# Hybrid attention and mixture-of-experts layer, one core: the twelve least loaded experts computed in three units of four instead of four pairs and one unit of four

## The chip, the cores and the metric

The kernel runs on one core of one Trainium2 chip. The metric is the device time of one execution in microseconds (us), the median over the runs; lower is better.

## What the reference computes

One decoder layer on 512 tokens of width 1024: a mixing sub-layer (sparse attention and retention) and then a channel sub-layer, a mixture of experts. The change touches only the second, whose core is this:

```
weights = g_top * e_top / sum(e_top)          # top-1 of 4 groups, then top-2 of 8 experts
for e in range(32):                           # D_MODEL 1024, D_EXPERT 256, all float32
    hid = silu(t @ w_gate_exp[e]) * (t @ w_up_exp[e])
    y = y + combine[:, e:e+1] * (hid @ w_down_exp[e])
h_res = h_res + gate2 * rms_norm(y)
```

Each token goes to two experts, so there are 1024 (token, expert) rows in all. Each expert has 1 MB gate, 1 MB up and 1 MB down weights (1 MB is 1024 KB here), 96 MB for the 32.

## The kernel before, in words

The mixing sub-layer is unrolled ahead. In the expert stage the 32 experts stand in *places*: experts 0 to 5 in places 0 to 5, and the others behind them, ordered by how many rows they got, most first. With the reference's inputs places 6 to 9 have 88, 77, 70 and 62 rows, places 10 to 17 have 58 down to 37, places 18 and 19 have 28 and 26, places 20 to 23 have 25, 25, 24 and 21, places 24 to 27 have 17, 17, 17 and 15, and places 28 to 31 have 13, 8, 3 and 1.

A *unit* is one tile of 128 rows, and `UNITS` (L52) says which places share it. A single expert has all 128 rows, two share it with 64 each, four with 32 each. In before there are 17 units: 0 to 2 are pairs (places 0 to 5), 3 to 6 pairs (10 to 17), 7 to 10 single experts (6 to 9), 11 to 15 pairs (18 to 27), 16 the last four. What does not fit goes to overflow tiles behind the units; with these loads there are none, in either kernel. The units' order, flattened, is `ORDER`, and `POS` is a place's number in it (from place 18 on the number is the same, but for the middle two of a unit of four, which are swapped).

What a unit does, all engines in step:

- GpSimd gathers its 128 token rows (`gather`, L2146; a row that nobody fills is not fetched). TensorE transposes them (`turn_x`, L1104), ScalarE copies them out.
- TensorE multiplies with gate and up (`gate_up`, L1131): 8 steps over the width, in each a 512-column matmul per expert, on that expert's 64 or 32 output rows. ScalarE and VectorE make the swish product.
- TensorE transposes the product (`turn_hid`, L1141) and multiplies with down (`down`, L1192). ScalarE and VectorE weigh the rows, GpSimd scatters them (`scatter`, L2158) to the rows of a (token, choice) table in memory. The last unit's rows are not scattered but added by a matmul (L1237).

TensorE's order is written out: gate_up(u+1), turn_hid(u), turn_x(u+2), down(u), and so on. The last unit is apart: it is loaded in halves (`HALVED`), and between them run filler matmuls (`stream`, L978).

The weights come by SyncE's queue, in a written order too. There are seven buffers for gate and up, six for down, taken in turn by POS. A load waits until the unit that used the buffer before it is through: `GU_FREED` is that unit's gate_up, `DOWN_FREED` that unit's down, seven and six positions back.

```
for u in range(DOWN_SLOTS // 2, HALVED):            # L760
    for place in UNITS[u]:
        if place in GU_FREED and place not in SOON:
            sp.wait_ge(gu_mm, GU_FREED[place])
            load_gate_up(sp, name(place), GU_SLOT[place], gu_in[GU_SLOT[place]])
    down_weights(u - 1)
down_weights(HALVED - 1)                            # L766; then the last unit in halves, L767 to L776
```

SyncE executes this in order: a load that waits holds up all that stand behind it. Behind the last unit's halves stand the reads of the (token, choice) table (L788), and from these VectorE and ScalarE make the output.

Before the units the routing (`routing`, on VectorE) computes places, the tile and row of each (token, expert) pair, and the small tables from which TensorE makes the index lists (L1072). `link` makes VectorE wait for the operation just issued before it goes on.

Of the kernel before, what the change touches and what calls it, by code (L numbers as in the profile page):

```python
# [30 lines left out]
NE = NG * EPG  # L31
# [7 lines left out]
MAGIC = 1.5 * 2.0 ** 23  # L39

TWO_PI = (6.28125, 0.0019350051879882812, 3.019916050268e-07)
HALF = P // 2
# [5 lines left out]
NEARLY = FIRST_UNITS * 2  # L48
AHEAD = 8
PAIRED = FIXED + WIDE  # L50
FOUR = NE - 4
UNITS = ([(p, p + 1) for p in range(0, FIXED, 2)] + [(p, p + 1) for p in range(PAIRED, PAIRED + AHEAD, 2)]  # L52
         + [(p,) for p in range(FIXED, PAIRED)] + [(p, p + 1) for p in range(PAIRED + AHEAD, FOUR, 2)]
         + [(FOUR, FOUR + 2, FOUR + 1, FOUR + 3)])
NU = len(UNITS)
ORDER = [p for places in UNITS for p in places]
POS = {p: n for n, p in enumerate(ORDER)}
# [21 lines left out]
ALU = mybir.AluOpType  # L79
# [199 lines left out]
def build(nc, t, out):  # L279
# [3 lines left out]
    with ExitStack() as ctx:  # L283
# [346 lines left out]
        def spare(at, n):  # L630

            return retbuf[:, 2048 + at:2048 + at + n]
# [11 lines left out]
        KEY, PLACE, STEP, FIRST = (sinT[:, i * NE:(i + 1) * NE] for i in range(4))  # L644
        LATE, BIG, SHIFT, OV, BINC, BEX = (spare(i * NE, NE) for i in range(6))
        FOURTH, FAR = spare(6 * NE, NE), spare(7 * NE, NE)
# [856 lines left out]
        def _(dve):  # L1503
            v = nc.vector
            chained = [0]

            def link(ins):

                chained[0] += 1
                ins.then_inc(v_chain, 1)  # L1510
                dve.wait_ge(v_chain, chained[0])
# [159 lines left out]
            def routing():  # L1671
# [4 lines left out]
                def flat(x):  # L1676
# [9 lines left out]
                                            in0=OTHER.unsqueeze(3).to_broadcast([P, NB, NG, EPG]), scalar=NEG,  # L1686
                                            in1=LG[:, :, NG:].rearrange("p b (g e) -> p b g e", g=NG), op0=ALU.mult,
                                            op1=ALU.add))
# [4 lines left out]
                for b in range(NB):  # L1693
# [15 lines left out]
                                            in1=cst[:, C_FIX:C_FIX + NEARLY].unsqueeze(1).to_broadcast([P, NB, NEARLY]),  # L1709
                                            op0=ALU.mult, op1=ALU.add))  # L1710
                link(v.scalar_tensor_tensor(out=EARLY_AT, in0=RANK[:, :, 0:NEARLY], scalar=float(HALF), in1=RANK_AT,
                                            op0=ALU.is_lt, op1=ALU.mult))
# [8 lines left out]
                                            op1=ALU.add))  # L1721
# [3 lines left out]
                for j in range(2):  # L1725
# [6 lines left out]
                                            op1=ALU.add))  # L1732
# [15 lines left out]
                for i in range(NE // 8):  # L1748
                    link(v.max(SORTED[:, 8 * i:8 * i + 8], KEY))
                    if i < NE // 8 - 1:  # L1750
# [5 lines left out]
                                            op1=ALU.subtract))  # L1756
# [15 lines left out]
                                            op1=ALU.mult))  # L1772
                v.tensor_tensor(FIRST, FIRST, LATE, ALU.add)
                link(v.scalar_tensor_tensor(out=SHIFT, in0=PLACE, scalar=float(AHEAD - FIXED), in1=BIG, op0=ALU.add,
                                            op1=ALU.mult))
                link(v.scalar_tensor_tensor(out=FIRST, in0=FIRST, scalar=1.0, in1=PLACE, op0=ALU.add, op1=ALU.add))
                v.tensor_scalar(STEP, BIG, -1.0, 2.0, ALU.mult, ALU.add)
                v.tensor_scalar(FOURTH, PLACE, float(FOUR), float(HALF), ALU.is_ge, ALU.mult)
                link(v.tensor_tensor(FIRST, FIRST, SHIFT, ALU.add))
                v.tensor_scalar(SHIFT, FIRST, 0.5, -0.75, ALU.mult, ALU.add)  # L1780
                link(v.tensor_tensor(OV, CNT, STEP, ALU.mult))
                v.scalar_tensor_tensor(out=FAR, in0=PLACE, scalar=float(FOUR + 2), in1=FOURTH, op0=ALU.is_ge,
                                       op1=ALU.mult)
                link(v.tensor_tensor(OV, OV, FOURTH, ALU.add))
                v.tensor_scalar(SHIFT, SHIFT, MAGIC, None, ALU.add)
                link(v.tensor_scalar(OV, OV, float(P), 0.0, ALU.subtract, ALU.max))
                v.tensor_scalar(SHIFT, SHIFT, MAGIC, None, ALU.subtract)
                link(v.tensor_scalar(OV, OV, 1.0 / P, (HALF - 0.5) / P, ALU.mult, ALU.add))
                v.scalar_tensor_tensor(out=FIRST, in0=SHIFT, scalar=float(P - 2), in1=FIRST, op0=ALU.mult, op1=ALU.add)
                link(v.tensor_scalar(OV, OV, MAGIC, None, ALU.add))  # L1790
                v.tensor_tensor(FIRST, FIRST, FAR, ALU.subtract)
                link(v.tensor_scalar(OV, OV, MAGIC, None, ALU.subtract))
                v.tensor_tensor(FIRST, FIRST, FOURTH, ALU.subtract)
                link(v.tensor_tensor_scan(BINC, ones[:, 0:NE], OV, 0.0, ALU.mult, ALU.add))
# [7 lines left out]
                                            in1=SHIFT.unsqueeze(1).to_broadcast([P, NB, NE]), op0=ALU.is_ge, op1=ALU.mult))  # L1802
# [36 lines left out]
            for s in steps:  # L1839
# [13 lines left out]
                elif s[0] == "idx":  # L1853
# [7 lines left out]
                    else:  # L1861
                        relay(v.scalar_tensor_tensor(out=m, in0=r, scalar=wi[:, b, h:h + 1], in1=m, op0=ALU.mult,  # L1862
                                                     op1=ALU.add), relu_used, i + 1)
# [71 lines left out]
                elif s[0] == "MOD":  # L1935
# [6 lines left out]
                    for n in range(2):  # L1942
# [6 lines left out]
                        elif m == 4:  # L1949
                            ins = v.scalar_tensor_tensor(out=S2[:, c], in0=o, scalar=1.0, in1=S2[:, c], op0=ALU.add,  # L1950
                                                         op1=ALU.mult)
                        ins.then_inc(mod_ready, 1)
                elif s[0] == "OUT":
                    shift_router()
                    for b in range(NB):
                        w = plan.bank[("wout", b)] * 512
                        dve.wait_ge(rooted, b + 2)
                        link(v.reciprocal(ssm[:, b:b + 1], rm[:, b:b + 1]))
                        if b == 0:
                            dve.wait_ge(mod_ready, 6)  # L1960
                            dve.wait_ge(x_in, 16)
                        relay(v.scalar_tensor_tensor(out=MIXN[b % 2], in0=psum[:, w:w + D], scalar=ssm[:, b:b + 1],
                                                     in1=G1, op0=ALU.mult, op1=ALU.mult), mix_n, b + 1)
                        v.tensor_tensor(x3[:, b, :], x3[:, b, :], MIXN[b % 2], ALU.add).then_inc(res_ready, 1)
                        if b == NB - 2:
                            logits(b - 2)
                        elif b == NB - 1:
                            logits(b - 2)
                            logits(b - 1)
                        dve.wait_ge(res_sq, b + 1)  # L1970
                        link(v.reciprocal(ss2[:, b:b + 1], r2[:, b:b + 1]))
                        if b >= 1:
                            dve.wait_ge(h2_out[(b - 1) % 2], 16 * ((b - 1) // 2 + 1))
                        link(v.scalar_tensor_tensor(out=H2, in0=x3[:, b, :], scalar=ss2[:, b:b + 1],
                                                    in1=S2, op0=ALU.mult, op1=ALU.mult))
                        v.tensor_tensor(H2, H2, T2, ALU.add).then_inc(h2_ready, 1)
                    routing()
# [115 lines left out]
            for c in HALVES:  # L2093
                v.scalar_tensor_tensor(out=last[:, 1, c], in0=last[:, 1, c], scalar=yss[:, b:b + 1], in1=x3[:, b, c],
                                       op0=ALU.mult, op1=ALU.add).then_inc(o_add, 1)
# [130 lines left out]
```

## Time and profile before

| what | value |
|---|---|
| median of 3 runs | 667.65 us (667.1 to 668.76) |
| the profiled execution: time, span | 668.33 us, 666.4 us |
| mean granted TensorE clock | 0.977 |
| busy: TensorE (PE), VectorE (DVE), ScalarE (ACT), GpSimd (POOL) | 626.2, 375.0, 206.1, 101.8 us |
| DMA over the span | 174.70 MB, mean 262 GB/s |

The span runs from the program's first instruction to its last; the execution's time has 1.9 us more around it. All times below are in us from the span's start. The expert stage begins at about 417 and ends with the span. A busy share is an average over stages, so the rows below are read by stretch.

### The profile page before, as it was taken

What the parts mean: (1) busy time and instruction counts of PE and PEld (TensorE: products, weight loads), DVE (VectorE), ACT (ScalarE), POOL (GpSimd) and SP (SyncE); (2) the same over time, 40 slices, a digit from 0 to 9 for tenths busy, and PEclk for the clock granted to TensorE, in tenths of its full rate; (3) what the DMA queues carried; (4) which work ended last, traced back from release to release, by engine and by line L of the source; (5) the groups of instructions that cost most, each with busy time, mean ns of one, the idle gap of its engine ahead of it and who ended that gap; (6) DMA issues with size and microseconds to landing.
All of it is one profiled execution on the core that took longest, in us unless ns stands there. A gap on an engine that the chain in (4) does not pass through costs nothing.

```text
span 666.4 us, 7075 instructions
## 1 busy us (share of the span) xinstructions
PE 626.2 (94%) x2391; PEld 294.7 (44%) x2391; DVE 375.0 (56%) x710; ACT 206.1 (31%) x410; POOL 101.8 (15%) x96
## 2 busy tenths in 40 slices
PE   3899999999999999999999999899999999979992
PEld 2664444343444444455644465434344443423330
DVE  3857968999886773246861459833233242322056
ACT  4506434434244545421121251113122121211023
POOL 1006533300233221000000001111211212110001
PEclk9799999999999999999999998999999999998997
DMA  9996552513407053060298656999999999999997
GB/s 310 382 382 221 216 177 75 183 70 99 155 0 253 1 195 122 18 243 31 98 385 338 232 190 228 329 383 421 418 423 418 420 420 420 417 419 413 408 411 160
DMA packets 51701, 174.70 MB, mean 262 GB/s; under 512 B 9528, under 2 KB 9680, under 8 KB 40784
## 3 DMA queue, kind: packets, MB, share of 16 engines
q1 hardware_dynamic: 44448, 160.26, 62.0%
q0 software_dynamic: 6160, 12.10, 5.7%
q10 hardware_dynamic: 1056, 1.87, 0.8%
q8 instruction: 20, 0.33, 0.2%
q14 instruction: 17, 0.14, 0.1%
HBM read 168.43 MB, written 15.21 MB: 276 GB/s over the span
## 4 chain that ended last, share of the span: by engine, by line
PE 74%; DVE 13%; DMA 5%; issue 4%; ACT 2%; SPq 1%; ACTq 0%; DVEq 0%; POOLq 0%
PE psum L809 17%; PE psum L1131 15%; PE psum L1192 9%; PE psum L810 8%; PE psum L993 8%; DVE score L1632 2%; DMA ring<-in_w_down_exp 2%; PE psum L1104 2%; DVE sm L1631 2%; DVE score L1862 2%; DVE rows L1535 2%; PE psum L950 2%; PE psum L970 2%; PE psum L958 1%; PE psum L933 1%
## 5 line engine op out<-in xcount | busy, mean ns | idle before, releaser
L809 PE MATMUL psum<-hT,ring 128*128 128x512 f32 (+1 forms) x320 | 136.4, 578 | 0.5 <-ACT hT L1315 0.5
L1131 PE MATMUL psum<-ring,hT 128*64 128x512 f32 (+2 forms) x320 | 92.2, 594 | 2.0 <-DMA ring<-in_w_up_exp 1.7
L809 PEld LDWEIGHTS psum<-hT,ring 128*128 128x128 f32 x320 | 59.9, 191 | 69.9 <-issue 61.6
L810 PE MATMUL psum<-ring,hT 128*128 128x512 f32 x192 | 85.2, 597 | 0.0
L1983 DVE TENSOR_SCALAR work<-work 128x256 f32<-128x256 f32 x16 | 4.6, 291 | 101.8 <-PE psum L1141 76.0
L1334 ACT ACTIVATE both_bufs<-psum 32x512 f32<-32x512 f32 (+2 forms) x68 | 38.4, 564 | 61.6 <-PE psum L809 58.1
L1535 DVE SCALAR_TENSOR_TENSOR rows<-ring,sm,rows 128x512 f32<-128x512 f32 x64 | 56.1, 876 | 1.7
L810 PEld LDWEIGHTS psum<-ring,hT 128*128 128x128 f32 x192 | 35.6, 190 | 44.6 <-issue 44.2
L1131 PEld LDWEIGHTS psum<-ring,hT 128*64 128x64 f32 (+2 forms) x320 | 31.7, 142 | 49.0 <-issue 46.3
L1433 ACT ACTIVATE work<-psum 128x256 f32<-128x256 f32 x17 | 6.5, 384 | 146.9 <-PE psum L1131 146.9
L1192 PE MATMUL psum<-ring,work 128*64 128x512 f32 (+1 forms) x160 | 40.1, 598 | 0.7 <-ACT work L1439 0.7
L2158 POOL DMA_INDIRECT pair_rows<-work,pid_t x16 | 16.0, 1001 | 152.8 <-DVE work L1995 152.8
L1131 PE MATMUL psum<-both_bufs,hT 128*64 128x512 f32 x64 | 31.1, 644 | 3.4 <-issue 3.4
L1131 PE MATMUL psum<-xs,hT 128*64 128x512 f32 x64 | 31.2, 644 | 0.0
L1995 DVE TENSOR_SCALAR work<-psum,sinT 128x512 f32<-128x512 f32 x17 | 12.8, 751 | 29.8 <-PE psum L1192 25.3
L2111 POOL TENSOR_TENSOR both_bufs<-both_bufs 128x512 f32<-128x512 f32 (+1 forms) x13 | 17.2, 1320 | 80.7 <-ACT both_bufs L1334 80.7
L1985 DVE RECIPROCAL work<-work 128x256 f32<-128x256 f32 x16 | 28.1, 1753 | 0.5
L1131 PE MATMUL psum<-rows,hT 128*64 128x512 f32 x64 | 28.2, 593 | 0.0
L993 PE MATMUL psum<-ring,work 128*128 128x512 f32 x64 | 28.0, 592 | 0.0
L993 PE MATMUL psum<-ring,hT 128*128 128x512 f32 x64 | 28.0, 592 | 0.0
L1631 DVE MAX8 sm<-score 128x8 f32<-128x256 f32 (+2 forms) x48 | 26.7, 556 | 1.2
L1877 DVE CUSTOM_DVE_ANT_0 xs<-psum,score 128x256 f32<-128x256 f32 (+2 forms) x24 | 12.4, 554 | 24.9 <-PE psum L950 24.8
(322 smaller groups left out, 900.7 us busy)
## 6 DMA issues: line engine op xcount, KB each, us to landing
ring<-in_w_down_exp SPq DMA_DIRECT2D x20, 1024.0 KB, 18.5
ring<-in_w_ada SPq DMA_DIRECT2D x8, 2048.0 KB, 13.6
ring<-in_w_in SPq DMA_DIRECT2D x7, 2048.0 KB, 8.8
ring<-in_w_gate_exp SPq DMA_DIRECT2D x14, 1024.0 KB, 20.0
ring<-in_w_up_exp SPq DMA_DIRECT2D x14, 1024.0 KB, 22.9
ring<-in_w_ada SPq DMA_DIRECT2D x16, 512.0 KB, 10.6
ring<-in_w_gate_exp SPq DMA_DIRECT2D x12, 512.0 KB, 15.4
ring<-in_w_up_exp SPq DMA_DIRECT2D x12, 512.0 KB, 15.7
```

The lines of the kernel that those rows point to most:

```text
L809: return pe.matmul(o[:, at], w[:, k, b * P:(b + 1) * P], hT3[:, k, at], **ends)
L810: return pe.matmul(o[:, :], hT3[:, k, b * P:(b + 1) * P], w[:, k, :], **ends)
L950: pe.matmul(o[:, 0:n], qaT[lo:lo + DH, h // 2, b * P:(b + 1) * P], kaT[lo:lo + DH, h // 2, 0:n], start=True, stop=True).then_inc(sc_done, 1)
L993: mm = pe.matmul(o[:, :], mixed, w[:, k, n * 512:(n + 1) * 512], start=(half == 0 and k == 0), stop=(half == 1 and k == KD // 2 - 1))
L1131: mm = pe.matmul(o[rows, :], XT[u % 2][:, k, rows], both(GU_SLOT[place])[:, k, :, :], start=(k == 0), stop=(k == KD - 1))
L1192: mm = pe.matmul(o[rows, :], HT[u % 2][:, i, rows], down_of(DOWN_SLOT[place])[:, i, n * 512:(n + 1) * 512], start=(i == 0), stop=(i == KF ...
L1334: ins = a.activation(SWAPPED[r % 2][here, at], bank(s)[there, at], ACT.Copy)
L1535: ins = v.scalar_tensor_tensor(out=acc, in0=w[:, k, :], scalar=sc_[:, k:k + 1], in1=acc, op0=ALU.mult, op1=ALU.add)
L1631: link(v.max(top8, m))
L1985: v.reciprocal(e, e).then_inc(gu_step, 1)
L2111: g.tensor_tensor(other, other, trig[table][:, 1, at], ALU.mult).then_inc(crossed, 1)
L2158: g.indirect_dma_start(out=y_dram, out_offset=bass.IndirectOffsetOnAxis(ap=pid_t[:, u:u + 1], axis=0), in_=YO[u % 2], in_offset=None, boun ...
```

## The change

`FOUR`, the place from which experts go in fours, moves from 28 to 20. Units 0 to 11 stay as they are. Places 20 to 31, which were four pairs (units 12 to 15) and one unit of four (16), become three units of four (12, 13 and 14). There are 15 units instead of 17, and the row and tile formulas in `routing` follow: `FAR` is now computed from the unit's number, and two operations of VectorE that were free to overlap are chained with `link`.

```
--- before.py
+++ after.py
@@ -48,10 +48,11 @@
 NEARLY = FIRST_UNITS * 2
 AHEAD = 8
 PAIRED = FIXED + WIDE
-FOUR = NE - 4
+QUADS = 3
+FOUR = NE - 4 * QUADS
 UNITS = ([(p, p + 1) for p in range(0, FIXED, 2)] + [(p, p + 1) for p in range(PAIRED, PAIRED + AHEAD, 2)]
          + [(p,) for p in range(FIXED, PAIRED)] + [(p, p + 1) for p in range(PAIRED + AHEAD, FOUR, 2)]
-         + [(FOUR, FOUR + 2, FOUR + 1, FOUR + 3)])
+         + [(f, f + 2, f + 1, f + 3) for f in range(FOUR, NE, 4)])
 NU = len(UNITS)
 ORDER = [p for places in UNITS for p in places]
 POS = {p: n for n, p in enumerate(ORDER)}
@@ -1779,16 +1780,15 @@
                 link(v.tensor_tensor(FIRST, FIRST, SHIFT, ALU.add))
                 v.tensor_scalar(SHIFT, FIRST, 0.5, -0.75, ALU.mult, ALU.add)
                 link(v.tensor_tensor(OV, CNT, STEP, ALU.mult))
-                v.scalar_tensor_tensor(out=FAR, in0=PLACE, scalar=float(FOUR + 2), in1=FOURTH, op0=ALU.is_ge,
-                                       op1=ALU.mult)
                 link(v.tensor_tensor(OV, OV, FOURTH, ALU.add))
                 v.tensor_scalar(SHIFT, SHIFT, MAGIC, None, ALU.add)
                 link(v.tensor_scalar(OV, OV, float(P), 0.0, ALU.subtract, ALU.max))
-                v.tensor_scalar(SHIFT, SHIFT, MAGIC, None, ALU.subtract)
+                link(v.tensor_scalar(SHIFT, SHIFT, MAGIC, None, ALU.subtract))
+                v.tensor_scalar(FAR, SHIFT, float(NU - QUADS), 0.0, ALU.subtract, ALU.max)
                 link(v.tensor_scalar(OV, OV, 1.0 / P, (HALF - 0.5) / P, ALU.mult, ALU.add))
                 v.scalar_tensor_tensor(out=FIRST, in0=SHIFT, scalar=float(P - 2), in1=FIRST, op0=ALU.mult, op1=ALU.add)
                 link(v.tensor_scalar(OV, OV, MAGIC, None, ALU.add))
-                v.tensor_tensor(FIRST, FIRST, FAR, ALU.subtract)
+                link(v.scalar_tensor_tensor(out=FIRST, in0=FAR, scalar=float(-HALF), in1=FIRST, op0=ALU.mult, op1=ALU.add))
                 link(v.tensor_scalar(OV, OV, MAGIC, None, ALU.subtract))
                 v.tensor_tensor(FIRST, FIRST, FOURTH, ALU.subtract)
```

The change moves weight loads in SyncE's order. This is its queue in before, from the down load of position 23 (buffer `work`) through the gate and up loads of positions 26 (`both_bufs`) and 27 (`xs`) to the last full down loads:

```order
L576 DMA work<-in_w_down_exp 128x2048 [waits y_mm]
L743 TENSOR_LOAD ctl [waits gu_mm]
L743 ISA x2
L555 ISA
L555 DMA both_bufs<-in_w_gate_exp 128x2048
L559 DMA both_bufs<-in_w_up_exp 128x2048
L743 TENSOR_LOAD ctl [waits gu_mm]
L743 ISA x2
L555 ISA
L555 DMA xs<-in_w_gate_exp 128x2048
L559 DMA xs<-in_w_up_exp 128x2048
L576 DMA ring<-in_w_down_exp 128x2048 [waits y_mm] x4
```

The same queue in after, from the gate and up loads of position 27 (`xs`) on; `hT` and `work` are the down buffers of positions 22 and 23, the first two `ring` rows are positions 20 and 21, the last four 24 to 27:

```order
L744 TENSOR_LOAD ctl [waits gu_mm]
L744 ISA x2
L556 ISA
L556 DMA xs<-in_w_gate_exp 128x2048
L560 DMA xs<-in_w_up_exp 128x2048
L577 DMA ring<-in_w_down_exp 128x2048 [waits y_mm] x2
L577 DMA hT<-in_w_down_exp 128x2048 [waits y_mm]
L577 DMA work<-in_w_down_exp 128x2048 [waits y_mm]
L577 DMA ring<-in_w_down_exp 128x2048 [waits y_mm] x4
```

Eight down loads (positions 20 to 27) now stand together behind position 27's gate and up, where four stood. Position 27's gate and up buffer was position 20's, so its load now waits for the gate_up of the whole unit 12 (places 20 to 23). The last two of the eight down loads (positions 26 and 27) use the buffers of positions 20 and 21 and wait for the down of unit 12.

TensorE's queue between the gate_up of the last but one unit and its down, in before:

```order
L1141 MATMUL psum<-cst,work 128x128 [waits ht_ev,hid_ready]
L1141 MATMUL psum<-cst,work 128x128
L1104 MATMUL psum<-cst,work 128x128 [waits xt_ev,xg_in0]
L1104 MATMUL psum<-cst,work 128x128 x3
L1104 MATMUL psum<-cst,work 128x128 [waits xt_ev]
L1104 MATMUL psum<-cst,work 128x128 x3
L1192 MATMUL psum<-ring,work 64x512 [waits ht_ev,y_evV,down_in1,down_in0]
```

And the same place in after:

```order
L1142 MATMUL psum<-cst,work 128x128 [waits ht_ev,hid_ready]
L1142 MATMUL psum<-cst,work 128x128
L1105 MATMUL psum<-cst,work 128x128 [waits xt_ev,xg_in0]
L1105 MATMUL psum<-cst,work 128x128 x3
L1105 MATMUL psum<-cst,work 128x128 [waits xt_ev]
L1105 MATMUL psum<-cst,work 128x128 x3
L1193 MATMUL psum<-ring,work 32x512 [waits down_in5,ht_ev,down_in4,y_evV,down_in3,down_in2]
L1193 MATMUL psum<-ring,work 32x512
```

The down of unit 12 now waits for four weight loads (buffers 2, 3, 4 and 5) where a pair's waited for two, and it stands behind the gate_up of unit 13, which waits for the four of its own.

## Rows read from the trace of the kernel before

**Rows 1.** The page: PE's busy time, and DMA's busy tenths in 40 slices of the span.

```profile
PE 626.2 (94%) x2391; PEld 294.7 (44%) x2391; DVE 375.0 (56%) x710; ACT 206.1 (31%) x410; POOL 101.8 (15%) x96
...
DMA  9996552513407053060298656999999999999997
```

**Rows 2.** Windows: stretch, length, busy per engine, granted clock, DMA share, GB/s.

```profile
530.00:580.00 50.00, 50.00 (x203) 21.39 (x202) 15.52 (x25) 10.69 (x22) 8.18 (x8) 1.00 1.02 420
580.00:610.00 30.00, 26.58 (x117) 9.83 (x116) 7.29 (x10) 5.18 (x10) 3.02 (x3) 0.89 1.01 416
610.00:640.00 30.00, 27.14 (x142) 9.94 (x145) 7.84 (x14) 4.15 (x9) 1.96 (x2) 1.00 1.03 410
...
600.00:605.00 5.00, 5.00 (x14) 1.53 (x12) 0.00 (x0) 0.00 (x0) 0.00 (x0) 0.50 1.02 417
```

**Rows 3.** The chain that ended last, 572 to 642: start, length, what.

```profile
572.66 6.87 PE psum L1131 x32
579.52 0.44 PE psum L1141 x2
579.96 0.89 PE psum L1104 x8
580.85 3.58 PE psum L1192 x16
...
596.22 3.42 issue
599.64 10.02 PE psum L1131 x32
...
627.06 14.92 DMA ring<-in_w_down_exp
```

**Rows 4.** PE's timeline: the two halves of the last unit's gate_up.

```profile
621.18 3.64 PE L1131 MATMUL psum<-ring,hT 128*32 128x512 f32 x32
...
631.83 3.64 PE L1131 MATMUL psum<-ring,hT 128*32 128x512 f32 x32 [1.66 <-DMA ring<-in_w_up_exp]
```

**Rows 5.** SyncE's L559 in 538.4 to 539: the up load of position 23.

```profile
L559 SPq DMA_DIRECT2D ring<-in_w_up_exp x1: 2090/2090/2090, 538.5 to 538.5; - x1
...
DMA to landing us min/median/max: 28.4/28.4/28.4
```

**Rows 6.** SyncE's L576 about 585: the down loads of positions 26 and 27.

```profile
L576 SPq DMA_DIRECT2D ring<-in_w_down_exp x2: 333/356/380, 584.5 to 584.9; - x2
...
DMA to landing us min/median/max: 23.0/24.0/25.1
```

**Rows 7.** SyncE's L788, the reads of the table (1 MB each).

```profile
L788 SPq DMA_DIRECT2D rows<-pair_rows x2: 334/384/434, 629.7 to 630.1; - x2
L788 SPq DMA_DIRECT2D both_bufs<-pair_rows x2: 893/984/1074, 630.6 to 631.5; - x2
...
DMA to landing us min/median/max: 14.7/17.8/20.4
```

**Rows 8.** DMA issues in 375.5 to 376.6, queue empty: KB, us to landing.

```profile
ring<-in_w_gate_exp SPq DMA_DIRECT2D x1, 1024.0 KB, 4.9
```

**Rows 9.** The page's DMA queues: packets, MB, share of 16 engines' span.

```profile
q1 hardware_dynamic: 44448, 160.26, 62.0%
q0 software_dynamic: 6160, 12.10, 5.7%
```

**Rows 10.** GpSimd's L2158, the scatters.

```profile
DMA to landing us min/median/max: 6.5/8.1/9.1
```

**Rows 11.** VectorE's timeline, a chained and an unchained operation, and PE's at 428.

```profile
422.26 0.29 DVE L1798 TENSOR_TENSOR score<-score,sinT 128x128 f32<-128x128 f32 x1
422.59 0.19 DVE L1799 TENSOR_TENSOR both_bufs<-both_bufs,sinT 128x32 f32<-128x32 f32 x1
422.70 0.28 DVE L1800 TENSOR_TENSOR score<-score,both_bufs 128x128 f32<-128x128 f32 x1
...
428.55 2.00 PE L1072 MATMUL psum<-work 128*128 128x66 f32 x16 [1.73 <-DVE work L1823]
```

More of the change, by code:

```diff
@@ L50 @@
 PAIRED = FIXED + WIDE
-FOUR = NE - 4
+QUADS = 3
+FOUR = NE - 4 * QUADS
 UNITS = ([(p, p + 1) for p in range(0, FIXED, 2)] + [(p, p + 1) for p in range(PAIRED, PAIRED + AHEAD, 2)]
          + [(p,) for p in range(FIXED, PAIRED)] + [(p, p + 1) for p in range(PAIRED + AHEAD, FOUR, 2)]
-         + [(FOUR, FOUR + 2, FOUR + 1, FOUR + 3)])
+         + [(f, f + 2, f + 1, f + 3) for f in range(FOUR, NE, 4)])
 NU = len(UNITS)
@@ L1781, in routing @@
                 link(v.tensor_tensor(OV, CNT, STEP, ALU.mult))
-                v.scalar_tensor_tensor(out=FAR, in0=PLACE, scalar=float(FOUR + 2), in1=FOURTH, op0=ALU.is_ge,
-                                       op1=ALU.mult)
                 link(v.tensor_tensor(OV, OV, FOURTH, ALU.add))
@@ L1786, in routing @@
                 link(v.tensor_scalar(OV, OV, float(P), 0.0, ALU.subtract, ALU.max))
-                v.tensor_scalar(SHIFT, SHIFT, MAGIC, None, ALU.subtract)
+                link(v.tensor_scalar(SHIFT, SHIFT, MAGIC, None, ALU.subtract))
+                v.tensor_scalar(FAR, SHIFT, float(NU - QUADS), 0.0, ALU.subtract, ALU.max)
                 link(v.tensor_scalar(OV, OV, 1.0 / P, (HALF - 0.5) / P, ALU.mult, ALU.add))
@@ L1790, in routing @@
                 link(v.tensor_scalar(OV, OV, MAGIC, None, ALU.add))
-                v.tensor_tensor(FIRST, FIRST, FAR, ALU.subtract)
+                link(v.scalar_tensor_tensor(out=FIRST, in0=FAR, scalar=float(-HALF), in1=FIRST, op0=ALU.mult, op1=ALU.add))
                 link(v.tensor_scalar(OV, OV, MAGIC, None, ALU.subtract))
```

## The prediction

> **What bounds the kernel now.** The page comes first, for where to look: PE is busy for 94% of the span, and DMA is at 9 tenths in nearly every slice of the last 40% [rows 1]. Both look full, so the two are told apart by stretch. In the windows the DMA share is 1.01 to 1.03 from 530 to 640, at 410 to 420 GB/s, while PE has idle time from 580 on [rows 2]. A PE that is busy for 50.00 of 50 us is no proof of a bound either, since the fillers and modelled ends count.
>
> So the third view is the chain [rows 3]. Until 596 it runs through PE: a pair costs gate_up 6.87, turn_hid 0.44, turn_x 0.89 and down 3.58, in sum 11.8 us. Then PE waits 3.42 us ahead of the last pair's gate_up, and the chain ends in a wait for the last down load, issued at 627.06 and landed 14.92 later, at 642.0. From there the tail to the end of the span at 666.4 is 24.4 us.
>
> Last, the landings. The up load of position 23 was issued at 538.5 and landed 28.4 us later, at 566.9 [rows 5]; the last full down load at 584.9, landed 25.1 later, at 610.0 [rows 6]. On an empty queue such a MB lands after 4.9 us [rows 8]. So 20 us and more of transfers lie ahead of each load, and what sets the landing is the sum of bytes ahead of it. The table's four reads land from 644.4 (629.7 and 14.7) to 651.9 (631.5 and 20.4), 2.5 us per MB [rows 7]; this is the price of a MB without gathers and scatters beside it. The kernel is bound by one stream of loads without a gap, from well ahead of 530 to 642, and PE keeps up with it closely.
>
> **The change part by part.**
>
> *PE's work.* Half a unit of four's gate_up takes 3.64 us [rows 4], so a whole one takes 7.3, a little over a pair's 6.87, for twice the experts. Two pair units less save 2 x 11.8 = 23.6 us of PE less 3 x 0.4. None of it is on the path: the weights are the same 96 MB, and the stream that brings them is full. It becomes waiting. The Trainium skill ("TensorE: Matmul & The Clock Gate", Part 3: packing small matmuls) has the rule that matmuls on different column groups of the array run concurrently, and measures 2.38x for three; by it alone this change would be a gain of the same size as the row gives, and it is one of the rivals below.
>
> *The stream.* Its bytes and their order behind 610 are the same. Two gathers and two scatters fall away, but the rows in them are the same 1024, and unfilled rows are not fetched. What an issue costs beside its bytes: SyncE's queue takes 62.0% of 666.4 = 413 us for 160.26 MB, 2.58 us per MB; at that rate the software queue's 12.10 MB would take 31 us, and it takes 5.7% = 38. The surplus of 7 us is that of 17 gathers, 17 scatters (with the last unit's blank one) and some plain transfers [rows 9]. Four of some 34 are at most 0.8 us; at the least 0. I take 0.4 us of gain.
>
> *New waits of SyncE.* In after the gate and up loads of positions 20 to 26 are freed by the gate_ups of units 6 to 11, as before. Unit 12's gate_up needs position 23, whose landing moves ahead of two down loads, from 566.9 to 566.9 - 2 x 2.7 = 561.5 (2.7 is the stream's mean with gathers and scatters beside: the 16 MB behind it land in 610.0 - 566.9 = 43.1 us). PE is free for it at 572.66 - 11.8 = 560.9. It ends at 561.5 + 7.3 = 568.8. On this waits position 27's load, whose turn in the stream is at about 585; 16 us of transfers cover it. Down loads 24 and 25 wait for unit 11's down at 568.8 + 0.44 + 0.89 + 3.58 = 573.7, with turns behind 600. Covered too.
>
> Down loads 26 and 27 are not. Take the stream without a gap: position 27's down would land at 610.0, as before. Ahead of it now stand, back to position 27's up load, eight down MB, and no gather or scatter falls between (a scatter lands after 6.5 to 9.1 us [rows 10], so unit 11's is through by 584; unit 12's comes after its down). At 2.5 us per MB position 27's up lands at 610.0 - 8 x 2.5 = 590.0, down load 23 at 600.0 and down load 25 at 605.0. PE in that stretch: unit 11's down ended at 573.7, so PE has idled for 16 us. After its 3.42 us wait the granted clock was 0.50, that is 1.2 GHz, and the gate_up took 10.02 for 6.87 [rows 2, 3]. So gate_up(13) ends at 590.1 + 10.0 + 0.4 = 600.5, then 0.44 + 0.89, and down(12) runs to 605.4. SyncE has stood at down load 26 until then; behind it are down load 27, the last unit's sixteen halves, its down halves and the table's reads. Issued at 605.5 on a queue that ran out at 605.0, load 26 lands 4.9 later, at 610.4, where a full stream has it at 607.5. The gap is 2.9 us, and everything behind it is later by that.
>
> Bounds of this term. With gate_up at full clock (6.87 + 0.4) down(12) is bound by down load 23 instead: 600.0 + 3.6 = 603.6, load 26 at 608.6, a gap of 1.1. If the MB ahead cost 2.7 as with a scatter beside them, 1.2 us more cover, and the gap is nil at full clock. If the half clock lasts through gate_up, transposes and down(12), these take 2 x 12.2 = 24.4 and end at 614.5; load 26 lands at 619.5, a gap of 12. The clock came back within 10 us in the one row there is, so I leave that end out. Between 1.1 and 2.9 I take 2.5, nearer to the row with a wait ahead of it, and keep 0 and 6.5 (down(12) alone at half clock, 3.6 more) for the range.
>
> By the Trainium skill ("DMA: Bandwidth & Descriptors", Latency and other measured facts) a DMA has about 2 us of fixed cost; with it in place of the row's 4.9 - 2.5 = 2.4 the gap would be 0.4 us shorter, an estimate. The trace has the longer one.
>
> *PE behind the gap.* Down load 27 lands at 612.5 + 0.4; down(13) ends by 617 at full clock, by 621 at half. The last unit's down halves 30 and 31 wait for it, with turns behind 634; the table's reads wait for its scatter, about 9 us on, at 630, with turns behind 644. Both covered. The last unit's first half may start at half clock, 3.6 us more; PE waits 1.66 us ahead of the second half, and from that one's end, 635.5, there are 6.5 us to the last landing [rows 3, 4]. Price 0, and some of 3.6 if it spills over.
>
> *Routing.* Two more operations are chained. A chained one lets the next begin 0.04 after its end, an unchained one 0.08 ahead of it [rows 11]: 0.24 us more, less about 0.07 for tables that are 31 instead of 33 wide. PE waits for this at 428, so its units up to 11 are later by 0.2; behind each load of SyncE there are already more than 5 us of transfers, which hide it.
>
> **Sum.** 2.5 - 0.4 = +2.1 us. On the profiled execution's own 668.33 that is 670.4; it lies 0.7 above the median of the runs shown, so I give 667.65 + 2.1, rounded to 669.9.
>
> **The rivals.**
>
> *PE was the bound.* Then 23.6 - 1.2 = 22 us go: 645. For it: PE's 94%, and a chain on PE until 596. Against it: the share of 1.02 over the whole stretch, which leaves no transfer that could land sooner, and the 3.42 us wait. With a part of it, the stream would still have to be shorter. I give 7% to this, and 3% to a gain of 2 to 4 us by gathers and scatters that cost more than the surplus says.
>
> *The gap is covered.* A slower stream ahead of load 26 or a gate_up at full clock: gap under 1.5, time 667.3 to 668.8. For it: the mean of 2.7 us per MB, with which 1.2 us of the gap are covered, and that gate_up's 10.02 is from one wait only. Against it: no gather or scatter should stand there. 20%.
>
> *Half clock lasts.* PE idles three times where before it did once: before gate_up(13), down(13) and the last unit. If the half clock reaches into down(12), 3.6 us are added to the gap; if it reaches the matmuls behind the last landing, which are about a down's, another 3.6. Time 672 to 677. It decides once the clock is back later than some 10 us after the work begins. For it: a wait of 3.42 us cost 10.02 - 6.87 = 3.15. Against it: the fillers ahead of the last unit, and that after that wait the clock was back within the gate_up. 17%.
>
> *The change doesn't do what it says*: an expert beyond place 20 with over 32 rows would open an overflow tile. The largest has 25. Below 1%.
>
> **How the numbers follow.** The forecast has 52%, its own range 668.7 to 671.5. The measurement tells 0.3%, 2.0 us, from nothing, and the forecast lies on that edge: I count 30 of its 52 as slower, 22 as same. With the rivals: slower 0.30 + 0.17 + 0.01 = 0.48, same 0.22 + 0.20 = 0.42, faster 0.10. The range from 666.8 to 673.5 leaves out the faster cases and the upper part of the half clock.
>
> **What would show it.** DMA share: still 1.0 up to 604, then a slice of 2 to 3 us that is empty, and 1.0 again up to 644. PE: an idle of some 16 us ahead of the gate_up of unit 13, that gate_up at about 10 us, and down loads 26 and 27 that land 5 to 7 us after their issue, where in before it was 23 and 25. The last down load lands at 644, and the tail is again 24.4. It is wrong if the empty slice is elsewhere (another load that waits, the first being position 27's), or if the last landing moves ahead of 641.

## The result and the profile after

The changed kernel takes 673.3 us (median of 6 executions, 670.8 to 674.4), the kernel before, measured beside it, 667.6 (6 executions, 667.1 to 670.1). The ratio is 1.0075, interval 1.0058 to 1.0092: 5.0 us slower, with 3.9 to 6.1 in the interval. The forecast's sum was 2.1 us. The profiled execution took 674.41 us, with a span of 672.6.

The page of after, PE's busy time and DMA's busy tenths, to be read beside [rows 1]:

```profile
PE 608.0 (90%) x2371; PEld 285.4 (42%) x2371; DVE 367.6 (55%) x700; ACT 201.1 (30%) x400; POOL 97.8 (15%) x92
...
DMA  8995551513307071240596575989999999989997
```

PE has 18 us less to do, and nothing of it reached the end. The row of DMA has the loss: in the expert stage there are two slices of 8, from 437 to 454 and from 588 to 605, where [rows 1] has nines. The windows of after, first the stretches of [rows 2], then the stretch around the end of the second in steps of 2 us (stretch, length, busy per engine, granted clock, DMA share, GB/s):

```profile
530.00:580.00 50.00, 45.32 (x199) 19.00 (x197) 14.37 (x20) 10.30 (x20) 6.07 (x6) 0.93 1.02 420
580.00:610.00 30.00, 13.86 (x108) 5.04 (x108) 3.85 (x6) 3.02 (x6) 1.98 (x2) 0.79 0.92 372
610.00:640.00 30.00, 20.60 (x96) 6.36 (x100) 0.75 (x1) 0.78 (x1) 0.98 (x1) 0.75 1.01 388
...
600.00:602.00 2.00, 1.80 (x18) 1.26 (x21) 1.64 (x2) 1.69 (x4) 0.00 (x0) 1.00 0.92 385
602.00:604.00 2.00, 2.00 (x24) 0.75 (x20) 1.25 (x3) 0.71 (x1) 0.00 (x0) 1.00 0.61 258
604.00:606.00 2.00, 1.38 (x14) 0.35 (x5) 0.75 (x1) 0.45 (x2) 0.00 (x0) 1.00 0.21 49
606.00:608.00 2.00, 0.00 (x0) 0.00 (x0) 0.00 (x0) 0.00 (x0) 0.98 (x1) 0.95 0.89 274
608.00:610.00 2.00, 0.00 (x0) 0.00 (x0) 0.00 (x0) 0.00 (x0) 0.00 (x0) 0.50 1.05 410
610.00:618.00 8.00, 4.28 (x23) 1.17 (x26) 0.00 (x0) 0.58 (x1) 0.00 (x0) 0.50 0.98 362
618.00:626.00 8.00, 3.39 (x20) 0.95 (x12) 0.75 (x1) 0.20 (x1) 0.98 (x1) 0.93 1.02 382
```

Until 600 the stream is as full as before. Then the share falls to 0.61 and 0.21, as the stream runs out. The last thing to see is easy to miss: from 610 to 626 the share is full again, and yet only 362 and 382 GB/s are moved, where before has 412 (606 to 614), 408 and 410. A share of 1 says that the engines have packets under way, not how many bytes they move.

The chain that ended last, from unit 12's gate_up to SyncE's two last full down loads, and its end:

```profile
564.67 9.86 PE psum L1132 x64
...
575.71 15.27 DMA xs<-in_w_up_exp
590.98 0.35 issue
591.33 8.45 PE psum L1132 x64
599.77 0.44 PE psum L1142 x2
600.22 0.89 PE psum L1105 x8
601.30 3.67 PE psum L1193 x32
605.00 0.33 SPq L577
...
633.17 14.90 DMA ring<-in_w_down_exp
648.07 0.14 issue
```

It is the forecast's path step by step: position 27's up lands, gate_up(13) runs, two turns, down(12), and only then SyncE's down load 26, at 605.0 (forecast 605.5). That the time agrees so well is in part luck: the up load landed 1.0 us later than forecast, in a stream that was already late by then (below), and gate_up(13) took 8.45 us and not 10.02. What SyncE waited for, and how long that load took (waits: engine line, releaser, us, times, longest):

```profile
SPq L577 <- PE psum L1193: 26.0, 2, 24.7
SPq L744 <- PE psum L1132: 15.6, 1, 15.6
```

```profile
L577 SPq DMA_DIRECT2D ring<-in_w_down_exp x1: 333/333/333, 605.0 to 605.0; - x1
...
DMA to landing us min/median/max: 5.4/5.4/5.4
```

The 15.6 us at L744 (position 27's gate and up) are covered, as forecast, though gate_up(12) ran partly at 1.2 GHz (9.86 us) and ended at 574.5, not at 568.8; the 24.7 at L577 are not. Load 26 landed 5.4 us after its issue, where before the last full down load took 25.1 [rows 6]. The last landing is at 648.07, 6.1 after that of before, and from there to the span's end are 24.5 us, the 24.4 of before: all of the loss is in the stream.

To place it, the times at which the same number of MB is left to move were read from the records of all DMA packets, and before's taken from after's:

| where (MB left, time in before) | after later than before by |
|---|---|
| 90 MB, 438.8 | -0.8 us |
| 86 MB, 449.9 | +1.3 |
| 23 MB, 600.0 | +1.2 |
| 22 MB, 602.4 | +4.55 |
| 18 MB, 612.0 | +5.4 |
| 14 MB, 621.8, and all that follow to 9 MB | +6.1 |

There are three steps: 2.2 us at about 440, 3.4 at the gap, and another 1.55 in the 20 us behind it. The forecast has only the second.

The first is at 428. PE's timeline in after (unit 1's gate_up behind the table's matmuls), and the windows of the same place:

```profile
428.00 2.00 PE L1073 MATMUL psum<-work 128*128 128x62 f32 x16 [2.13 <-DVE work L1823]
429.93 8.78 PE L1132 MATMUL psum<-ring,hT 128*64 128x512 f32 x32
```

```profile
428.00:434.00 6.00, 6.00 (x28) 3.18 (x30) 5.33 (x12) 0.00 (x0) 2.79 (x2) 0.72 1.00 335
...
438.00:441.00 3.00, 3.00 (x20) 1.67 (x18) 1.72 (x2) 1.85 (x4) 0.00 (x0) 1.00 0.37 97
```

PE waits 2.13 us where it waited 1.73 [rows 11]. After it the clock is granted at 0.5 for part of the next gate_up, which takes 8.78 us for a pair's 6.87 [rows 3]; the load that waits for that gate_up comes after the queue has run out, and the share from 438 to 441 is 0.37. In before it is 0.89 in the same stretch: even there the cover was all but used up.

### The profile page after: what moved, and what is told of

Its sections match the earlier page's. It is cut to its first block, busy times and chain, and to the rows that moved or that the text cites. A ratio compares the mean times of both kernels' runs of the same rounds, so it can differ in the third digit from the quotient of the medians.

```text
span 672.6 us, 6987 instructions
## 1 busy us (share of the span) xinstructions
PE 608.0 (90%) x2371; PEld 285.4 (42%) x2371; DVE 367.6 (55%) x700; ACT 201.1 (30%) x400; POOL 97.8 (15%) x92
## 3 DMA queue, kind: packets, MB, share of 16 engines
q10 hardware_dynamic: 1056, 1.87, 0.9%
## 4 chain that ended last, share of the span: by engine, by line
PE 65%; DVE 16%; DMA 10%; SPq 4%; issue 2%; ACT 2%; ACTq 0%; DVEq 0%
PE psum L810 17%; PE psum L1132 12%; PE psum L811 8%; PE psum L994 8%; PE psum L1193 5%; DMA ring<-in_w_up_exp 5%; DVE score L1633 2%; DMA xs<-in_w_up_exp 2%; DMA ring<-in_w_down_exp 2%; DVE sm L1632 2%; DVE score L1862 2%; SPq L572 2%; DVE rows L1536 2%; SPq L582 2%; PE psum L971 2%
## 5 line engine op out<-in xcount | busy, mean ns | idle before, releaser
L1132 PEld LDWEIGHTS psum<-ring,hT 128*64 128x64 f32 (+2 forms) x320 | 30.2, 149 | 64.9 <-issue 63.9
L1193 PE MATMUL psum<-ring,work 128*64 128x512 f32 (+2 forms) x160 | 38.5, 655 | 8.5 <-DMA ring<-in_w_down_exp 8.3
L2158 POOL DMA_INDIRECT pair_rows<-work,pid_t x14 | 14.0, 1003 | 158.2 <-DVE work L1995 158.2
L1132 PE MATMUL psum<-xs,hT 128*64 128x512 f32 (+1 forms) x64 | 32.3, 664 | 4.1 <-DMA ring<-in_w_up_exp 4.1
L1995 DVE TENSOR_SCALAR work<-psum,sinT 128x512 f32<-128x512 f32 x15 | 11.3, 750 | 35.4 <-PE psum L1193 31.2
L1132 PE MATMUL psum<-rows,hT 128*64 128x512 f32 (+1 forms) x64 | 29.6, 617 | 0.0
L1132 PE MATMUL psum<-both_bufs,hT 128*64 128x512 f32 (+1 forms) x64 | 29.6, 617 | 0.0
L1633 DVE MATCH_REPLACE8 score<-sm,score 128x256 f32<-128x256 f32 (+2 forms) x48 | 26.0, 542 | 0.0
L1877 DVE CUSTOM_DVE_ANT_0 xs<-psum,score 128x256 f32<-128x256 f32 (+2 forms) x24 | 12.4, 553 | 24.9 <-PE psum L951 24.8
```

What stands on the lines that cost most here:

```text
L1132: mm = pe.matmul(o[rows, :], XT[u % 2][:, k, rows], both(GU_SLOT[place])[:, k, :, :], start=(k == 0), stop=(k == KD - 1))
L1193: mm = pe.matmul(o[rows, :], HT[u % 2][:, i, rows], down_of(DOWN_SLOT[place])[:, i, n * 512:(n + 1) * 512], start=(i == 0), stop=(i == KF ...
L1633: link(v.match_replace(m, top8, m, TAKEN))
L2158: g.indirect_dma_start(out=y_dram, out_offset=bass.IndirectOffsetOnAxis(ap=pid_t[:, u:u + 1], axis=0), in_=YO[u % 2], in_offset=None, boun ...
```

## The experiments

All ratios are against the kernel before on the same chip, with its 95% interval. "Stream" is the lateness against before's trace in the manner of the table above, at 86, 23, 22 and 14 MB left.

**The change again.** For the spread of its profile and as the base of the others.

> The changed kernel unchanged, timed again and profiled once more. In its first trace the stream of loads was 2.2 us later behind 439, because the gate_up of unit 1 ran its first 3.4 us at half clock (8.78 instead of 7.09 us). Theory A (the half clock at 430 follows from the change, by the longer wait for the routing tables): it is there again, and the gate_up takes 8.8. Theory B (it is chance, where the clock's fall lies against the wait): it can be absent, gate_up 7.1, and that execution's span is near 670.4 instead of 672.6. Both expect an empty stretch of the stream at 602 to 606 again.

674.4 us, ratio 1.0087 [1.0065, 1.0109]. Stream +2.0, +1.8, +4.9, +6.5 (the third is read at 21.8 MB, since 22 MB lies inside the step in this profile and gives +4.25): the same three steps, of 3.5 (from -1.5 at 90 MB), 3.1 and 1.6. Sizes of single steps move by half a microsecond and more between executions; that there are three does not.

**Loads put ahead.** Three half loads of the last unit go ahead of down loads 26 and 27, so that SyncE has 3 MB more to issue before it waits for down(12).

```
-            down_weights(HALVED - 1)
+            def downs(places):
+                for place in places:
+                    sp.wait_ge(y_mm, DOWN_FREED[place])
+                    load_down(sp, name(place), DOWN_SLOT[place], down_in[DOWN_SLOT[place]])
+            early = UNITS[HALVED][:3]
+            downs(UNITS[HALVED - 1][:2])
+            for place in early:
+                sp.wait_ge(gu_mm, GU_FREED[place])
+                load_half(sp, name(place), GU_SLOT[place], 0, gu_in[GU_SLOT[place]])
+            downs(UNITS[HALVED - 1][2:])
```

> The first-half gate and up loads of three of the last unit's experts (3 MB, freed at about 574) stand ahead of down loads 26 and 27, which then have about 7.5 us more of transfers ahead of them. Theory of the gap (SyncE stands at down load 26 with an empty stream): the stream has no hole at 605, the last load lands 4 to 5 us earlier, time 4 to 5 us under the changed kernel, 667.5 to 669.5. Rival (the loss is TensorE's half clock in the last three units): same time as the changed kernel, within 1 us. Rival (a PE that waits for four experts at once is late at the end, whatever the order): no gain either, since down(13) even comes some 5 us later.

671.8 us, ratio 1.0049 [1.0031, 1.0068]; stream +2.0, +1.8, +1.8, +1.7. The gap is gone and with it the slow stretch behind it; the window at the place of the gap:

```profile
604.00:608.00 4.00, 1.28 (x10) 0.32 (x2) 0.75 (x1) 0.39 (x1) 0.98 (x1) 1.00 1.02 408
```

So the gap is what it was forecast to be: SyncE stands at down load 26. But the stream won 4.8 us against the change's second profile and the time only 2.5, less than the 4 to 5 expected, and what was left, 3.3 us, is more than the 1.7 of the stream.

**A filler at 428.** Three filler calls ahead of PE's wait for the routing's table, first in the changed kernel alone, then with the loads put ahead, then in the kernel before.

```
             def late_rows():
+                stream(ps[6], 3)
                 pe.wait_ge(slot_ready, 1)
```

> Three filler matmuls (1.4 us) ahead of TensorE's wait for the routing tables at 428 in the changed kernel. Theory: the idle time of 2.1 us there makes the clock fall to half in some executions; with the fillers it stays, gate_up of unit 1 takes 7.1 in each profile, the 2 MB behind 439 are issued 1 us earlier and the time is 1 to 2 us under the changed kernel. Rival (this early loss is hidden by the queue later on): no change within 0.5 us.

> Both edits in the changed kernel. If the two losses are separate holes in one stream they add: 5 to 7 us under the changed kernel, 666 to 668, level with the kernel before or up to 1 us below it, since nothing else of the change costs anything on the stream. If they are one cause, no more than the better of the two.

> The three fillers ahead of the wait at 428 in the kernel before. Theory (the clock falls there by chance in both kernels, more often with the longer wait): the median moves by 0 to 1 us and the executions above 669 disappear. Rival (only the changed kernel is hit): no change.

Ratios 1.0082 [1.0062, 1.0102], 1.004 [1.0023, 1.0056] and 0.9996 [0.9978, 1.0015]. In the three profiles the clock is at 1.00 from 428 to 434 and the early step is not there (streams at 86 MB: -1.4, 0 and +0.6). The time answers much less: 0.5 and 0.9 thousandths against the same kernels without it, which the intervals do not tell from nothing. The expectations were too hopeful: the second kernel stayed at 670.5 us for 666 to 668, and in the third four of twelve executions are still above 669.

The third profile, with both edits, gave the next question. Its stream is level with before to the end (0, -0.2, -0.2, -0.3), and yet its span is 668.4 for 666.4. Its chain that ended last does not pass through the last down load but through PE:

```profile
617.82 5.74 PE psum L1206 x32
...
625.48 3.57 PE psum L1145 x32
629.05 5.35 PE psum L991 x12
634.40 3.57 PE psum L1145 x32
637.97 2.77 PE psum L991 x6
640.74 0.12 PE psum L1165
```

Down load 27 stands behind three more MB and lands at 617.47; down(13) runs partly at 1.2 GHz, 5.74 us for 3.6; the last unit starts at 625.5, and between its halves stand 5.35 us of fillers (L991, PE's filler helper). In before the halves start at 621.18 and 631.83, the second after a wait of 1.66 for its load [rows 4]; here at 625.48 and 634.40 with no wait. PE, with 18 us less work, is the bound from 617.8 until its last matmul of the unit ends at 648.0.

**Fewer fillers between the halves.** 2 calls in place of 6, with both edits; then the same with 2 in place of 3 calls at 428 (three take 2.6 us, more than the wait that they fill); then with none at 428.

```
                     if u >= HALVED and k == KD // 2:
-                        stream(ps[XT_BANK[1]], 6)
+                        stream(ps[XT_BANK[1]], 2)
```

> The kernel with both edits (loads put ahead, filler at 428) and, new, 2 fillers in place of 6 between the halves of the last unit's gate_up. Theory: with both edits the stream is level with before, and what is left of its 2.0 us of span (668.4 to before's 666.4) is TensorE: its down(13) ended at 623.6, and from there the chain runs through TensorE without a wait, 5.35 us of it fillers between the halves. Four fillers of 0.9 us fewer let the second half start when its load lands, at about 632 in place of 634.4: span 666.4 to 667, ratio to before 1.000 to 1.002. Rival (the rest is the tail's own or noise of one profile): no change from that kernel's 1.004. Rival (the idle in place of the fillers drops the clock, and what follows runs at half of it): 1.005 or more.

> As the kernel with 2 fillers between the halves, but 2 in place of 3 fillers at 428: 1.8 us of the 2.1 us idle, so the table's matmuls start on time. Theory: 0 to 0.6 us better than with 3: ratio 0.999 to 1.002; not faster than before by a measurable amount, since the stream carries the same 96 MB and only two gathers and two scatters less. Rival (2 fillers leave 0.3 us idle and the clock falls all the same): as the kernel without filler at 428, about 2 us worse, 1.003 to 1.005.

> As the kernel with loads put ahead, filler at 428 and 2 fillers between the halves, but without the filler at 428: what is left of the loss is the early gap, if it is one. Theory: PE's wait of about 2.1 us at 428 drops the clock, gate_up(1) takes about 8.8 in place of 7.1, the load behind it is issued after the queue ran out, and the whole stream is 1.5 to 2 us later to its end: ratio 1.002 to 1.003. Rival (the early gap is given back or not there in most executions): as with the filler, 1.000.

| kernel | median, executions | ratio, interval |
|---|---|---|
| 2 between the halves, 3 at 428 | 668.1, 12 | 1.0002 [0.9986, 1.0018] |
| 2 between the halves, 2 at 428 | 668.0, 12 | 0.9995 [0.9977, 1.0014] |
| 2 between the halves, 0 at 428 | 668.0, 12 | 1.0007 [0.9987, 1.0027] |

The first answers the question: against the same kernel with 6 calls it wins 3.8 thousandths, so 2.5 us of the loss left there were these fillers. (What fewer fillers do with the change's own order of loads was not run; in after PE waits 0.66 us for the last down load behind them, so by its trace they cost nothing there.) The same chain in it now ends in a load again, and the span is 666.1:

```profile
626.72 14.87 DMA ring<-in_w_down_exp
...
641.73 1.92 PE psum L1178 x16
```

With the fillers cut, the wait for the early table is worth 0.5 to 1.2 thousandths, again not told from nothing. The rival expected for the third (1.000) is as good as the theory's 1.002. Its profile shows why: it had no half clock at 428 at all, after a wait of 1.97 us.

```profile
427.53 2.00 PE L1085 MATMUL psum<-work 128*128 128x62 f32 x16 [1.97 <-DVE work L1835]
429.46 7.09 PE L1144 MATMUL psum<-ring,hT 128*64 128x512 f32 x32
```

The early step is there in some executions only: at waits of 1.87, 1.88 and 2.13 us in three profiles, all of kernels with the change, and not in five others at 1.72 to 1.97, three of them with the change and two without it. None of the three kernels is measurably faster than before.

**Is PE the bound?** The kernel before with 12 filler calls ahead of the gate_up of unit 8.

```
+FILL = {8: 12}
...
+                if u in FILL:
+                    pe.wait_ge(xt_ev, 2 * u + 2)
+                    stream(ps[XT_BANK[1]], FILL[u])
```

> In the kernel before 12 filler matmuls (5.4 us) ahead of the gate_up of unit 8. If TensorE was the bound there, units 8 to 14 are 5.4 us later, the last pair's gate_up 2 us and so the end 2 to 5 us. If the stream is the bound, the loads' releases come 5.4 us later but each still has 20 us and more of transfers ahead of it, TensorE's wait at 596 shrinks, and the time moves by less than 1 us.

668.8 us, ratio 0.9996 [0.9977, 1.0015]; stream within 0.4 all along. A filler call turned out to be two matmuls of 0.43 us, 0.87 in sum, so this is 10.4 us more work for PE than before, at no cost. The rival of the gain fails by this alone.

**How the gap is priced.** Two kernels were meant to give PE other work around the gap: fillers that keep the clock up ahead of gate_up(12) and gate_up(13) (8 and 24 calls), and 8 calls between the last turn and down(12), for a known delay.

```
+FILL = {12: 8, 13: 24}
```

```
+                if u == NS - 2:
+                    pe.wait_ge(xt_ev, 2 * NU)
+                    stream(ps[XT_BANK[1]], 8)
```

> In the changed kernel fillers keep TensorE at work while it waits ahead of the gate_ups of units 12 (8 matmuls, 3.6 us) and 13 (24, 10.8 us). The prediction had the half clock in the gate_up of unit 13 as 1.8 of its 2.9 us of gap; then 1 to 2 us are gained. The trace of the changed kernel has down(12) start 0.4 us behind the landing of its last down load, so by it at most 0.4 us hangs on the clock: the gate_ups take 7.3 and the time stays within 0.7 us of the changed kernel.

> In the changed kernel 8 filler matmuls (3.6 us) between the last transposition and down(12), whose end frees down load 26. Theory of the gap: down load 26 is issued 3.6 us later on an empty stream, so the last landing and the time are 3.3 to 3.9 us later, one for one. Rival (the time is lost elsewhere): under 1.5 us.

680.5 us, ratio 1.0167 [1.0136, 1.0199], and 680.0 us, ratio 1.016 [1.0126, 1.0194]. Both expectations missed, since they took half the price of a filler call. The chain of the first, ahead of down(12), and then that of the second:

```profile
579.34 20.80 PE psum L980 x48
600.13 7.00 PE psum L1136 x64
...
608.47 3.62 PE psum L1197 x32
612.11 0.33 SPq L578
```

```profile
600.93 7.10 PE psum L979 x16
608.03 3.62 PE psum L1196 x32
611.66 0.33 SPq L577
```

The 24 calls last 20.80 us and so outlast the wait that they should fill. What the two show is the price. SyncE is released at 612.1 and 611.7, 7.1 and 6.7 us later than in after. Streams at 86, 23, 22 and 14 MB are 0.0, -0.1, +11.4, +12.9 and -0.25, -0.4, +11.0, +12.4, so the final lateness is 6.8 and 6.3 more than in after. The gap grows one for one with the end of down(12). In the second it is truly empty:

```profile
604.00:606.00 2.00, 2.00 (x6) 0.95 (x5) 0.00 (x0) 0.00 (x0) 0.00 (x0) 1.00 0.00 0
...
608.00:610.00 2.00, 2.00 (x21) 0.64 (x24) 0.00 (x0) 0.04 (x1) 0.00 (x0) 1.00 0.00 0
```

And the slow stretch behind it costs 1.5 and 1.4 us, as in after, though the gap is over three times as long. So it goes with the restart and not with the length.

**Fillers that fit.** 4 and 12 calls, 3.5 and 10.4 us.

> The changed kernel with fillers that fit the idle: 4 (3.5 us of the 4.09) ahead of gate_up(12), 12 (10.4 of the 11.9) ahead of gate_up(13). Both gate_ups should run at full clock, about 7.0 in place of 9.86 and 8.45. Theory: down(12) is held by down load 23's landing, 600.9, so it starts at most 0.4 sooner, the gap stays (3.4, less 0.4 at most), and its price behind stays: 1.006 to 1.008, as the changed kernel. Rival (the half clock makes the loss): down(12) ends by 603.6 and the gap goes to 1 us or less: 1.002 to 1.004.

673.0 us, ratio 1.0081 [1.0054, 1.0107]; stream -0.5, -0.5, +2.2, +3.4. Half of the edit worked:

```profile
563.50 7.05 PE psum L1136 x64
...
589.09 8.40 PE psum L1136 x64
...
599.01 3.67 PE psum L1197 x32
602.70 0.33 SPq L578
```

Unit 12's gate_up ran at full clock, 7.05 us for 9.86; unit 13's did not; 3.17 us of its wait were left over. Down(12) started 0.4 us after down load 23 had landed, here as in after. The median is that of the change, but the profiled execution was its fastest, 671.1, so single steps of it are not pressed. Whether a full clock in gate_up(13) alone would shorten the gap stays untried; in after there is nothing for it to win, since down(12) began 0.4 us behind the landing of down load 23 (issued 577.6, landed 23.3 later, at 600.9):

```profile
L577 SPq DMA_DIRECT2D work<-in_w_down_exp x1: 379/379/379, 577.6 to 577.6; - x1
...
DMA to landing us min/median/max: 21.3/22.3/23.3
```

## Why the prediction was right in its direction, and too small

The measured 673.3 lies inside the stated range of 666.8 to 673.5, by 0.2 us, but outside the forecast's own 668.7 to 671.5, and the wide range reaches so far by a half clock in down(12), which did not occur. That it holds is luck.

*What bounds the kernel.* Right. 10.4 us of work added to PE cost nothing that the interval shows (0.9977 to 1.0015), and 18 us taken from it gained nothing.

*The gap.* The place, the waiting instruction and its time were right: SyncE at down load 26, released at 605.0 for 605.5; position 27's up landed at 590.98 for 590.0. The edit that puts three loads ahead removes it. The size was off. The step that failed is "the gap is 2.9 us, and everything behind it is later by that", of which 2.5 were taken. The traces show 3.4 in after, and 3.1, 3.6 and 2.8 in the three other profiles with the same order of loads and no added delay of down(12) to speak of, a mean of 3.2. To it comes a part that the sum does not have at all, a restart of 1.55, 1.6, 1.7 and 1.2, mean 1.5. The term is 4.7 us, not 2.5. The upper bound of 6.5 held it, but for another reason, half a clock in down(12), which did not happen (3.67 us).

The hole itself, 2.9 forecast and 3.2 measured, comes out nearly right because two errors offset each other. The prediction takes it as load 26's landing less its landing in a full stream, 607.5. In after load 26 landed at 610.4, as forecast, but in a stream already 1.2 us late, so this working gives 610.4 - 607.5 - 1.2 = 1.7; with fillers that fit (released at 602.7, landed at 608.3, stream 0.5 early) it gives 1.3. Measured were 3.4 and 2.8. What it leaves out is that the stream runs dry before its last load has landed: load 25 landed at 605.8, and from 602 to 604 the share was 0.61, where a full stream already moves bytes of the loads behind.

Two things make the gap dear. The stream does not stop at once: the share is 0.92, 0.61 and 0.21 in the three steps of 2 us ahead of the new loads. The Trainium skill ("DMA: Bandwidth & Descriptors", Two DMAs through the same engine are not ordered) says that nothing orders transfers across the 16 engines. The trace's falling share agrees with engines that finish at different times, though it does not list them one by one. And for 16 us and more behind it some packets are slow. From the records of the packets of SyncE's queue: those of 4 KB take 174 ns in the mean from 614 to 622 in after, for 163 in before and in the kernel with the loads put ahead; those of 8 KB 370 from 606 to 614, for 314 and 310. The usual packet is no slower: the medians are 159 ns for 161, and 309 for 313. The mean is raised by a minority that takes about twice as long, 7% of the 4 KB packets (377 ns) and 18% of the 8 KB ones (630 ns). Why is open. It went with a queue that had just been empty in all six profiles that have the gap, and in after it had gone by 630 (408 GB/s from 630 to 636).

*Gathers and scatters, 0.4 us of gain.* Not measurable here. The two best kernels, which have this gain and no gap, are at 1.0002 and 0.9995.

*Routing, price 0.* Not right as reasoned. "Behind each load of SyncE there are already more than 5 us of transfers" is false for the loads at 439: the share there is 0.89 in before. The added wait itself was sized well: 1.72 and 1.73 us in two profiles without the change, 1.85 to 2.13 in six with it, mean 1.93 (a seventh, the one with the delayed down, shows 0.55). But in three of these six the next gate_up ran partly at 1.2 GHz and the stream lost 2.2 to 3.7 us there. With two profiles of before, neither of which has it, it is not shown that the change makes it likelier. Against that the median moves little: the filler that removes it gave 0.5, 0.9 and 0.5 thousandths in three pairs, about 0.4 us, unresolved in each.

*PE behind the gap, price 0.* Right for the changed kernel, whose chain ends in a load. It was near, though. The prediction counts 6.5 us from the end of the second half to the last landing; fillers and the first part of the last unit's down fill most of them, and PE's wait for the last down load was 1.01 us in before and 0.66 in after. Once the gap is closed, PE is the bound of the end by 2.5 us, through down(13) at half clock and fillers that were there to keep the clock up.

*The rivals.* PE was not the bound. The gap was not covered. The half clock came more often than the prediction had it (in after gate_up(12) took 9.86, down(13) 5.76 and the last unit's first half 5.91 us), but in down(12) it was gone (3.67 us), and the tail is unchanged. The measured 673.3 lies in the range that the half clock's rival gave, 672 to 677, but its mechanism is not the cause.

*The sum.* 4.7 - 0.4 and 0.4 for the early step in the median make 4.7 us; measured were 5.0 and 5.8 in two comparisons. From the other side: putting loads ahead and cutting the fillers together bring 1.0087 to 1.0007, 5.3 us.

## What to carry to other kernels

When work is taken from an engine that isn't the bound, look at what the full stream waits for: units of twice the size free their buffers later, and in a queue that is executed in order one late release stops all behind it. Price a gap as the time without issue, counted from where the share begins to fall and not from the last landing, and add the way up, here about 1.5 us more than the hole itself, whether it was 3 or 11 us long. When the gap is closed, ask what comes next: fillers sized for the old order can be the new bound.

## What the runs showed of the hardware

- In after the stream that had run out moved 274 GB/s in the 2 us from the first new packets, then 362 and 382 GB/s over 16 us with a share of 0.98 and 1.02, before it was back at 402 and over.
- A wait of PE of about 1.9 us was followed by a granted clock of 0.5, 1.2 GHz, in some executions and not in others (1.87, 1.88 and 2.13 us with it; 1.72, 1.73, 1.85, 1.88 and 1.97 without). Twelve executions of one kernel spread over 3.2 to 5.5 us, and the profiled one alone does not tell an effect of 2 us.
- A filler matmul of 128x512 in float32 counts as two matmul instructions in the trace, together 0.87 us.
